# Casting most weight tiles of a streaming encoder from HBM to HBM one stage early, and loading them as bf16 images

## The chip, the cores and the metric

One Trainium2 chip, all 8 of its cores, one program on every core, each with its own two prompt sequences and one sample sequence. Nothing is exchanged between cores. The metric is the device time of the slowest core in microseconds (us), lower is better.

## The reference

Two layers, each a token mixer followed by a gated convolutional feed-forward block (FFN), then a last RMSNorm. All inputs and weights are float32 (f32); `D_MODEL` is 1024, `D_FF` 2816.

```python
def trunk_layer(x, lp, pos0, past):
    z = rmsnorm(x, lp['g_mix']) @ lp['w_in']          # (B, T, 2048)
    ...
    x = x + concatenate([o_attn, o_conv, o_gmlp, o_pool]) @ lp['w_out']
    up = rmsnorm(x, lp['g_ffn']) @ lp['w_up']         # (B, T, 5632)
    up, ffn_state = causal_dwconv(up, ffn_past, lp['ffn_conv_w'])
    gate, val = jnp.split(up, 2, axis=-1)
    x = x + (jax.nn.silu(gate) * val) @ lp['w_down']
```

Only the way in which `w_up` and `w_down` reach the cores is touched here. The matmuls take bf16 weights, so each weight has to be cast from f32 once.

## The kernel before, in words

**Units and stages.** A core's two prompts of 2048 positions are cut into eight units of 512 columns. A part is a unit in a layer; `CHAIN` lists the 16 parts in order: units 0 and 1 in layer 0, units 0 and 1 in layer 1, units 2 and 3 in layer 0, and so on. The sample sequence (32 columns) goes along as a second part of parts 0 (layer 0) and 2 (layer 1). The program has 18 stages. In stage s the mixer of part s (`mp`) and the FFN of part s - 1 (`fp`) are interleaved, so stage 0 has a mixer only. From stage 4 on the output of finished parts (`op`) is normalised and stored as well.

**Slots.** A stage is 22 up slots (`slot_up`, j = 0 to 21, line 254), one for each up tile, and 16 down slots (`slot_down`, d = 0 to 15, line 345), one for each down tile. Every engine runs the same `program()` (line 236) with its own version of each piece. So the order of the calls in these two functions is the order of the instructions in each engine's queue. There is no planner; what is late waits on a semaphore, and all that stands behind it in that engine's queue waits too.

**FFN weights.** An up tile is 128 x 2048 elements (1 MB in f32, 512 KB in bf16), a down tile 128 x 1408 (704 KB and 352 KB). The FFN tiles of a stage, numbered t = 0 to 37 (`NUT` = 22 up, `NDT` = 16 down), go through a ring of four slots, `wF` (in the trace `wsF`). `f_load(s, t)` is called three tiles ahead of the use: `self.f_load(s, j + 3)` in an up slot, `self.f_load(s, NUT + d + 3)` in a down slot; the last three calls of a stage fetch tiles 0 to 2 of the next one. For stage 1, tiles 0, 1 and 2 are fetched in stage 0 at d = 2, 4 and 8. A load waits until TensorE has used what was in the slot (`f_free`, line 1713).

**Casting stages.** `cast(i)` (line 218) is true for parts 0 and 2, so for the FFN in stages 1 and 3, which is the first use of each layer's weights. There GpSimd's `f_load` (line 1383, its DMA on line 1392) casts the f32 tile from `wu` or `wd` into the slot, and SyncE's `f_store` (line 1593, DMA on 1600) writes the slot as a bf16 image to `im_u` or `im_d` in HBM. In a casting stage `f_free` also waits for that store. In all other stages SyncE's `f_load` (line 1581, DMA on 1591) loads the image, after waiting for `f_stored`. Casting DMAs are issued by GpSimd and run on queue q0 (software); those of SyncE run on q1 (hardware).

**Mixer weights.** They work in the same way with their own ring of three slots, `wM` (`wsM`), and 12 tiles of 512 KB in bf16 per layer: GpSimd's `m_cast` (line 1373) for parts 0 and 2, so in stages 0 and 2, `m_store` to `im_m`, SyncE's `m_load` otherwise. Part 0 has its tiles 3 to 6 in the `wF` slots and 7 to 11 in the `act` buffer (activations of the FFN, free in stage 0); `first_tiles` (line 1355), called in stage 0 at j = 8, casts the latter.

**Who does what in an up slot.** TensorE makes 16 matmuls of 512 columns (line 750; the stage's first tile on lines 759 and 760), and with a sample part 16 of 32 columns. ScalarE and VectorE apply the three taps of the convolution out of PSUM (lines 794, 1276 to 1286), GpSimd adds and multiplies (line 1329), ScalarE does the silu. A down tile is 11 matmuls (line 782) for each part.

The part of `slot_up` around the change:

```python
        if s == 0 and j == 8:
            self.first_tiles()
        if j == 9:
            self.norm_rs(main, "M")
```

Of the kernel before, what the change touches and what calls it, by code (L numbers as in the profile page):

```python
# [15 lines left out]
DEPTH = 2  # L16
# [4 lines left out]
HK = NJ // 2  # L21
# [3 lines left out]
NUT = NJ  # L25
NDT = 16
NFT = NUT + NDT
NST = 16
# [189 lines left out]
def cast(i):  # L218
    return i in (0, 2)


class Engine:
# [11 lines left out]
    first_tiles = m_load = f_load = f_store = m_store = end = piece  # L234
# [19 lines left out]
    def slot_up(self, s, j, mp, fp, op):  # L254
# [40 lines left out]
        if s == 0 and j == 8:  # L295
            self.first_tiles()
        if j == 9:
            self.norm_rs(main, "M")
# [1012 lines left out]
class GpSimd(Engine):  # L1311
# [19 lines left out]
    last = None  # L1331
# [51 lines left out]
    def f_load(self, s, t):  # L1383
        c = self.c
        s, t = (s + 1, t - NFT) if t >= NFT else (s, t)
        if s > NST or not cast(s - 1):
            return
        for w in c.f_free(s, t):
            self.e.wait_ge(*w)
        l = CHAIN[s - 1][1]  # L1390
        src, n = (c.d["wu"][l * NUT + t], 2048) if t < NUT else (c.d["wd"][l * NDT + t - NUT], HK * 128)
        self.e.dma_start(out=c.f_tile(s, t)[:, 0:n], in_=src).then_inc(*c.f_sig(s, t).inc("f", s, t))

# [101 lines left out]
class SyncE(Engine):  # L1495
# [85 lines left out]
    def f_load(self, s, t):  # L1581
        c = self.c
        s, t = (s + 1, t - NFT) if t >= NFT else (s, t)
        if s > NST or cast(s - 1):
            return
        for w in c.f_free(s, t):
            self.e.wait_ge(*w)
        self.e.wait_ge(*c.f_stored(s, t))
        l = CHAIN[s - 1][1]
        src, n = (c.d["im_u"][l * NUT + t], 2048) if t < NUT else (c.d["im_d"][l * NDT + t - NUT], HK * 128)  # L1590
        self.e.dma_start(out=c.f_tile(s, t)[:, 0:n], in_=src).then_inc(*c.f_sig(s, t).inc("f", s, t))

    def f_store(self, s, t):
        c = self.c
        if not cast(s - 1):
            return
# [26 lines left out]
class Context:  # L1623
# [75 lines left out]

    def f_sig(self, s, t):  # L1700
        return (self.s.fcast if cast(s - 1) else self.s.fload)[self.fat["f", s, t] % 4]
# [7 lines left out]
    def f_stored(self, s, t):  # L1709
        s0 = 1 if CHAIN[s - 1][1] == 0 else 3  # L1710
        return self.f_st(s0, t).at("f", s0, t)

    def f_free(self, s, t):
# [5 lines left out]
        return [done] + ([self.f_st(i, k).at("f", i, k)] if cast(i - 1) else [])  # L1719
# [39 lines left out]
def emit(known):  # L1759
# [8 lines left out]
    d = {}  # L1768
# [13 lines left out]
    with ExitStack() as es:  # L1782
# [81 lines left out]
        s.fcast, s.fload, s.fstore = many("fcast", 4), many("fload", 4), many("fstore", 4)  # L1864
        s.acast, s.astore = many("acast", 5), many("astore", 5)
# [81 lines left out]
```

## Time and profile before

| | |
|---|---|
| runs of the kernel, us | 3344.66, 3014.95, 3002.8 |
| median, us | 3014.95 |
| the profiled execution, us | 3008.21 |
| its span on the slowest core (core 2), us | 3006.6 |
| spans of the eight cores, us | 2971.8 to 3006.6 |
| mean granted TensorE clock on core 2, share of full speed | 0.984 |
| TensorE matmuls busy | 2744.3 us (91%) |
| VectorE busy | 1918.0 us (64%) |
| ScalarE busy | 1558.7 us (52%) |
| GpSimd busy | 1508.1 us (50%) |
| moved by DMA | 473.00 MB |

All times are of one profiled execution on its slowest core, in microseconds from the start of the span. TensorE's first matmul of stage 1 (line 759) starts at 140.99 us and that of stage 2 at 353.30, that of stage 3 at 570.43 and that of stage 4 is at 772.15. A busy time counts instructions, a wait is the time in which an engine stood before an instruction, with what released it. Full speed of the TensorE clock is 2.4 GHz.

### The profile page before, as it was taken

How to read it: one execution, taken by the hardware profiler on the slowest of the kernel's cores; microseconds unless marked ns; L12 is line 12 of the kernel's file. 1: busy time of each engine (PE TensorE's matmuls, PEld its weight loads, DVE VectorE, ACT ScalarE, POOL GpSimd, SP SyncE). 2: the span in 40 equal slices, each digit the busy share in tenths (PEclk: the TensorE clock that was granted, in tenths of full speed). 3: DMA queues.
4: the chain of work that ended last, by engine and by line, in shares of the span. 5: the costliest groups of instructions: out<-in, count | busy, mean ns of one | idle time of the engine just before them, and what ended most of it. 6: DMA issues, size and time to landing. Idle time of an engine off the chain costs nothing.

```text
span 3006.6 us, 56101 instructions; the slowest of 8 cores (2971.8 to 3006.6 us)
## 1 busy us (share of the span) xinstructions
PE 2744.3 (91%) x14760; PEld 1271.9 (42%) x15039; DVE 1918.0 (64%) x4133; ACT 1558.7 (52%) x3240; POOL 1508.1 (50%) x1651
## 2 busy tenths in 40 slices
PE   4788898889899999999999899999999999999997
PEld 1334444434344444444444344444444344444443
DVE  3577475586576747667574765757575675757573
ACT  1465264465554646455454645546464654536462
POOL 2375364365554636455454545535465544626463
PEclk9799999999999999999999999999999999999998
DMA  9498845888745544454644644444464645444353
GB/s 194 109 203 197 186 141 124 194 199 190 220 136 177 161 132 148 133 162 137 188 146 130 188 128 161 137 151 137 148 192 119 204 133 152 137 147 139 117 177 116
DMA packets 159647, 473.00 MB, mean 157 GB/s; under 512 B 21742, under 2 KB 23408, under 8 KB 159344
## 3 DMA queue, kind: packets, MB, share of 16 engines
q1 hardware_dynamic: 143904, 421.66, 44.7%
q0 software_dynamic: 15440, 47.75, 10.6%
q8 instruction: 135, 2.21, 0.3%
q14 instruction: 168, 1.38, 0.2%
HBM read 451.96 MB, written 65.12 MB: 172 GB/s over the span
## 4 chain that ended last, share of the span: by engine, by line
PE 64%; DVE 10%; issue 8%; ACT 7%; DMA 7%; POOL 3%; SPq 1%; DVEq 0%; ACTq 0%; POOLq 0%
PE psb L750 26%; PE psb L782 14%; PE psb L585 9%; PE psb L731 7%; PE psb L622 3%; DMA wsF<-im_u 2%; DVE cc L1280 1%; DMA im_d<-wsF 1%; DVE hnF L1039 1%; ACT L794 1%; ACT cc L794 1%; POOL sq L1329 1%; ACT Pn L794 1%; ACT ct L794 1%; DVE cc L1276 1%
## 5 line engine op out<-in xcount | busy, mean ns | idle before, releaser
L750 PE MATMUL psb<-hnF,wsF 128*128 128x512 bf16 x5281 | 1206.2, 382 | 64.2 <-DMA wsF<-im_u 30.0
L750 PEld LDWEIGHTS psb<-hnF,wsF 128*128 128x128 bf16 x5376 | 518.4, 98 | 703.7 <-issue 111.7
L794 ACT ACTIVATE cc<-psb,coltS 128x512 f32<-128x512 f32 x704 | 475.7, 687 | 556.1 <-PE psb L750 485.8
L782 PE MATMUL psb<-act,wsF 128*128 128x512 bf16 x2706 | 645.3, 381 | 16.6 <-issue 3.8
L1329 POOL TENSOR_TENSOR cc<-cc,ct 128x511 f32<-128x511 f32 x352 | 447.1, 1270 | 203.0 <-DVE fhalo L1286 137.5
L1329 POOL TENSOR_TENSOR act<-cc 128x512 bf16<-128x512 f32 x352 | 462.9, 1317 | 0.1
L1276 DVE SCALAR_TENSOR_TENSOR cc<-psb,coltS,cc 128x511 f32<-128x511 f32 x352 | 262.6, 746 | 219.0 <-ACT cc L794 218.6
L782 PEld LDWEIGHTS psb<-act,wsF 128*128 128x128 bf16 x2816 | 264.8, 98 | 315.3 <-issue 24.8
L585 PE MATMUL psb<-hnM,wsM 128*128 128x512 bf16 x1562 | 375.5, 382 | 5.7 <-DVE hnM L1039 2.4
L1280 DVE SCALAR_TENSOR_TENSOR cc<-psb,coltS,cc 128x510 f32<-128x510 f32 x352 | 261.4, 743 | 62.9 <-ACT ct L794 61.7
L1278 DVE SCALAR_TENSOR_TENSOR cc<-psb,coltS,cc 128x510 f32<-128x510 f32 x352 | 263.5, 749 | 37.7 <-DVE cc L1276 1.4
L1329 POOL TENSOR_TENSOR cc<-cc,hcon 128x4 f32<-128x4 f32 x264 | 54.5, 206 | 448.4 <-DVE fhalo L1286 447.8
L1329 POOL TENSOR_TENSOR sq<-hnF 128x512 bf16<-128x512 f32 x64 | 81.2, 1270 | 330.2 <-ACT hnF L794 177.3
L794 ACT ACTIVATE ct<-psb,coltS 128x511 f32<-128x511 f32 x352 | 240.3, 683 | 0.0
L585 PEld LDWEIGHTS psb<-hnM,wsM 128*128 128x128 bf16 x1608 | 156.0, 98 | 195.9 <-issue 17.7
L794 ACT ACTIVATE cc<-cc 128x512 f32<-128x512 f32 x352 | 221.7, 630 | 22.0 <-POOL cc L1329 21.6
L731 PE MATMUL psb<-mixT,wsM 128*128 128x512 bf16 x957 | 222.4, 380 | 7.5 <-DMA wsM<-wm 6.3
L794 ACT ACTIVATE hnF<-xT 128x512 f32<-128x512 f32 x128 | 80.1, 629 | 286.9 <-DVE xT L1264 273.7
L1264 DVE TENSOR_TENSOR xT<-psb,xT 128x512 f32<-128x512 f32 x128 | 88.5, 692 | 206.2 <-PE psb L731 206.1
L1295 DVE TENSOR_TENSOR xT<-psb,xT 128x512 f32<-128x512 f32 x128 | 88.4, 690 | 185.7 <-PE psb L782 185.4
L1329 POOL TENSOR_TENSOR scr<-pp 64x526 f32<-64x526 f32 (+3 forms) x54 | 52.4, 971 | 242.3 <-ACT ast L794 85.5
L794 ACT ACTIVATE hnM<-xT 128x512 f32<-128x512 f32 x192 | 113.5, 627 | 77.0 <-DVE xT L1295 69.9
(199 smaller groups left out, 3050.0 us busy)
## 6 DMA issues: line engine op xcount, KB each, us to landing
wsF<-im_u SPq DMA_DIRECT2D x308, 512.0 KB, 4.1
wsM<-im_m SPq DMA_DIRECT2D x168, 512.0 KB, 4.0
wsF<-im_d SPq DMA_DIRECT2D x224, 352.0 KB, 3.1
wsF<-wu POOLq DMA_DIRECT2D x44, 512.0 KB, 8.0
im_u<-wsF SPq DMA_DIRECT2D x44, 512.0 KB, 7.4
xT<-x_p SPq DMA_DIRECT2D x64, 256.0 KB, 7.9
y_p<-yb SPq DMA_DIRECT2D x64, 256.0 KB, 6.1
wsF<-wd POOLq DMA_DIRECT2D x32, 352.0 KB, 7.3
```

What stands on the lines that cost most here:

```text
L585: ins = e.matmul(b[:, 0:n], lhsT=wt[:, o:o + 128], rhs=p.hnM[:, k, 0:n], start=k == 0, stop=k == 7)
L622: ins = e.matmul(b[0:nt, 0:384], lhsT=h, rhs=w, start=k == 0, stop=k == 7)
L731: ins = e.matmul(b[:, 0:n], lhsT=wt[:, o:o + 128], rhs=p.mixT[:, k, 0:n], start=q == 0, stop=q == 7)
L750: ins = e.matmul(b[:, p.sm * h * 256:p.sm * h * 256 + n], lhsT=wt[:, o:o + 128], rhs=p.hnF[:, k, 0:n], start=k == 0, stop=k == 7)
L782: ins = e.matmul(b[:, 0:n], lhsT=wt[:, k * 128:(k + 1) * 128], rhs=p.act[:, half * HK + k, 0:n], start=half == 0 and k == 0, stop=half == ...
L794: return self.e.activation(out=out, in_=in_, func=func, **kw)
L1264: e.tensor_tensor(out=p.xT[:, c, 0:n], in0=self.ps("wo", *p.id, c)[:, 0:n], in1=p.xT[:, c, 0:n], op=ALU.add).then_inc(*s.dve_x.inc("wo", * ...
L1276: e.scalar_tensor_tensor(out=c[:, 0, 1:n], in0=b0[:, 0:n - 1], scalar=tap[:, 0, j, 1:2], in1=c[:, 0, 1:n], op0=ALU.mult, op1=ALU.add).then ...
L1278: e.scalar_tensor_tensor(out=c[:, 0, 2:n], in0=b0[:, 0:n - 2], scalar=tap[:, 0, j, 0:1], in1=c[:, 0, 2:n], op0=ALU.mult, op1=ALU.add).then ...
L1280: e.scalar_tensor_tensor(out=c[:, 1, 2:n], in0=b1[:, 0:n - 2], scalar=tap[:, 1, j, 0:1], in1=c[:, 1, 2:n], op0=ALU.mult, op1=ALU.add).then ...
L1295: e.tensor_tensor(out=p.xT[:, c, 0:n], in0=self.ps("dn", *p.id, c)[:, 0:n], in1=p.xT[:, c, 0:n], op=ALU.add).then_inc(*s.dve_x.inc("dn", * ...
L1329: return self.e.tensor_tensor(out=out, in0=a, in1=b, op=op)
```

## The change

Tiles "ahead" are all 16 down tiles and 13 of the 22 up tiles of each layer (`AHEAD_UP` is 0, 1, 2, 3, 4, 6, 9, 11, 12, 14, 17, 19, 20). GpSimd casts them straight from `wu` and `wd` in HBM to `im_u` and `im_d` in HBM (`f_ahead`): for layer 0, 21 tiles in stage 0 at j = 8 and 8 in stage 1 (slots 0 to 7); for layer 1, 17 in stage 2 (slots 0 to 16) and 12 in stage 3 (slots 0 to 11). These DMAs wait for nothing. In the casting stages 1 and 3 SyncE loads these tiles as images, after a wait for a semaphore that two up tiles or four down tiles share. The other 9 up tiles (5, 7, 8, 10, 13, 15, 16, 18, 21) are cast into their slots and stored as before.

```diff
--- before.py
+++ after.py
@@ -219,6 +219,15 @@
     return i in (0, 2)
 
 
+AHEAD_UP = [0, 1, 2, 3] + [t for t in range(4, NUT) if (t + t // 4) % 2]
+AHEAD = {0: (0, AHEAD_UP + [NUT + d for d in range(8)]), 1: (0, [NUT + d for d in range(8, NDT)]),
+         2: (1, AHEAD_UP + [NUT + d for d in range(4)]), 3: (1, [NUT + d for d in range(4, NDT)])}
+
+
+def ahead(t):
+    return t >= NUT or t in AHEAD_UP
+
+
 class Engine:
 
 
@@ -231,7 +240,7 @@
     setup = fin_sq = fin_sum = fin_rs = fin_y = fin_store = x_load = state_mix = state_ffn = state_save = norm_sq = norm_sum = norm_rs = norm_hn = tables = piece
     proj_q = proj_k = conv_h = conv_c = conv_b = proj_u = gelu_u = value = value_rs = value_ln = gate = pool_in = pool_mean = pool_out = piece
     scores = exps = softmax = turn = attend = back = history = out = up = up_tail = halo = down_first = down = piece
-    first_tiles = m_load = f_load = f_store = m_store = end = piece
+    first_tiles = f_ahead = m_load = f_load = f_store = m_store = end = piece
 
     def program(self):
         parts = self.c.parts
@@ -294,6 +303,10 @@
                 self.norm_sq(p, "M", j - 4)
         if s == 0 and j == 8:
             self.first_tiles()
+            for t in AHEAD[0][1]:
+                self.f_ahead(0, t)
+        if 1 <= s < 4 and j < len(AHEAD[s][1]):
+            self.f_ahead(AHEAD[s][0], AHEAD[s][1][j])
         if j == 9:
             self.norm_rs(main, "M")
         if 10 <= j < 14:
@@ -1383,13 +1396,18 @@
     def f_load(self, s, t):
         c = self.c
         s, t = (s + 1, t - NFT) if t >= NFT else (s, t)
-        if s > NST or not cast(s - 1):
+        if s > NST or not c.f_cast(s, t):
             return
         for w in c.f_free(s, t):
             self.e.wait_ge(*w)
         l = CHAIN[s - 1][1]
         src, n = (c.d["wu"][l * NUT + t], 2048) if t < NUT else (c.d["wd"][l * NDT + t - NUT], HK * 128)
         self.e.dma_start(out=c.f_tile(s, t)[:, 0:n], in_=src).then_inc(*c.f_sig(s, t).inc("f", s, t))
+
+    def f_ahead(self, l, t):
+        c = self.c
+        dst, src, n = (c.d["im_u"][l * NUT + t], c.d["wu"][l * NUT + t], 2048) if t < NUT else (c.d["im_d"][l * NDT + t - NUT], c.d["wd"][l * NDT + t - NUT], HK * 128)
+        self.e.dma_start(out=dst, in_=src, max_dma_last_dim=n * 4).then_inc(*c.ahead_sig(l, t)[0].inc("a", l, t))
 
     def norm_sq(self, p, kind, k):
         e, s, n = self.e, self.s, p.n
@@ -1581,7 +1599,7 @@
     def f_load(self, s, t):
         c = self.c
         s, t = (s + 1, t - NFT) if t >= NFT else (s, t)
-        if s > NST or cast(s - 1):
+        if s > NST or c.f_cast(s, t):
             return
         for w in c.f_free(s, t):
             self.e.wait_ge(*w)
@@ -1592,7 +1610,7 @@
 
     def f_store(self, s, t):
         c = self.c
-        if not cast(s - 1):
+        if not c.f_cast(s, t):
             return
         l = CHAIN[s - 1][1]
         dst, n = (c.d["im_u"][l * NUT + t], 2048) if t < NUT else (c.d["im_d"][l * NDT + t - NUT], HK * 128)
@@ -1697,8 +1715,20 @@
     def f_tile(self, s, t):
         return self.m["wF"][self.fat["f", s, t] % 4]
 
+    def f_cast(self, s, t):
+
+        return cast(s - 1) and not ahead(t)
+
+    def ahead_sig(self, l, t):
+
+        if t >= NUT:
+            k = (t - NUT) // 4
+            return self.s.ahead_d[l][k], NUT + 4 * k + 3
+        k = AHEAD_UP.index(t) // 2
+        return self.s.ahead_u[l][k], AHEAD_UP[min(2 * k + 1, len(AHEAD_UP) - 1)]
+
     def f_sig(self, s, t):
-        return (self.s.fcast if cast(s - 1) else self.s.fload)[self.fat["f", s, t] % 4]
+        return (self.s.fcast if self.f_cast(s, t) else self.s.fload)[self.fat["f", s, t] % 4]
 
     def f_st(self, s, t):
         return self.s.fstore[self.fat["f", s, t] % 4]
@@ -1708,6 +1738,10 @@
 
     def f_stored(self, s, t):
         s0 = 1 if CHAIN[s - 1][1] == 0 else 3
+        if ahead(t):
+            l = CHAIN[s - 1][1]
+            sig, last = self.ahead_sig(l, t)
+            return sig.at("a", l, last)
         return self.f_st(s0, t).at("f", s0, t)
 
     def f_free(self, s, t):
@@ -1716,7 +1750,7 @@
             return [self.m_done(i, k), self.m_st(i, k).at("m", i, k)]
         y = (i - 1, final_x(i - 1))
         done = self.s.pe_ffn.at("up", *y, k, 1) if k < NUT else self.s.pe_ffn.at("dn", *y, k - NUT)
-        return [done] + ([self.f_st(i, k).at("f", i, k)] if cast(i - 1) else [])
+        return [done] + ([self.f_st(i, k).at("f", i, k)] if self.f_cast(i, k) else [])
 
     def rope_before(self, name, p):
 
@@ -1862,6 +1896,8 @@
         s.pool_mix, s.pool_ffn, s.pool_norm, s.pool_fin = (signal(n) for n in ("poolmix", "poolffn", "poolnorm", "poolfin"))
         s.mcast, s.mload, s.mstore = many("mcast", 3), many("mload", 3), many("mstore", 3)
         s.fcast, s.fload, s.fstore = many("fcast", 4), many("fload", 4), many("fstore", 4)
+        s.ahead_u = [many(f"aheadu{l}", (len(AHEAD_UP) + 1) // 2) for l in range(DEPTH)]
+        s.ahead_d = [many(f"aheadd{l}", 4) for l in range(DEPTH)]
         s.acast, s.astore = many("acast", 5), many("astore", 5)
         s.ld_tab, s.st_y, s.st_stg = many("ldtab", 2), many("sty", 4), many("ststg", 2)
         s.st_state = {k: signal("st" + k, 16) for k in ("k", "c", "p", "f")}
```

## Rows read from the trace of the kernel before

**Rows 1.** The page: TensorE's busy time, and in tenths for 40 slices of 75 us

```profile
PE 2744.3 (91%) x14760; PEld 1271.9 (42%) x15039; DVE 1918.0 (64%) x4133; ACT 1558.7 (52%) x3240; POOL 1508.1 (50%) x1651
...
PE   4788898889899999999999899999999999999997
```

**Rows 2.** Windows: length, busy PE, PEld, DVE, ACT, POOL, then clock, DMA share, GB/s

```profile
36.00:80.00 44.00, 35.79 (x209) 16.39 (x212) 27.62 (x79) 6.49 (x19) 3.95 (x8) 0.92 0.87 192
80.00:141.00 61.00, 42.37 (x295) 20.41 (x299) 32.73 (x95) 30.10 (x98) 26.23 (x38) 0.78 0.41 103
...
141.00:261.00 120.00, 99.39 (x688) 47.02 (x701) 98.96 (x262) 71.20 (x169) 69.89 (x97) 0.96 0.92 202
...
366.00:470.00 104.00, 93.52 (x473) 41.93 (x480) 74.60 (x172) 61.35 (x109) 62.24 (x72) 0.97 0.54 156
...
574.00:687.00 113.00, 95.55 (x710) 46.86 (x720) 96.98 (x258) 73.66 (x176) 74.04 (x100) 1.00 0.92 207
```

**Rows 3.** TensorE's waits, 141 to 261 us: us in total, times, longest

```profile
PE psb L750 <- DVE fhalos L1286: 6.9, 7, 1.5
...
PE psb L750 <- DMA wsF<-wu: 5.5, 3, 4.5
```

**Rows 4.** Timeline of TensorE in stage 1: start, us, form, idle before

```profile
164.91 5.28 PE L750 MATMUL psb<-hnF,wsF 128*128 128x512 bf16 x16 [4.50 <-DMA wsF<-wu]
```

**Rows 5.** Timeline of TensorE, start of stage 2

```profile
359.88 5.08 PE L750 MATMUL psb<-hnF,wsF 128*128 128x512 bf16 x16 [2.97 <-DMA wsF<-im_u]
365.68 3.61 PE L750 MATMUL psb<-hnF,wsF 128*128 128x512 bf16 x16 [0.72 <-DMA wsF<-im_u]
372.25 10.05 PE L750 MATMUL psb<-hnF,wsF 128*128 128x512 bf16 x37 [2.96 <-DMA wsF<-im_u]
```

**Rows 6.** Timeline of TensorE, start of stage 4

```profile
782.22 3.61 PE L750 MATMUL psb<-hnF,wsF 128*128 128x512 bf16 x16 [1.47 <-DMA wsF<-im_u]
789.53 8.75 PE L750 MATMUL psb<-hnF,wsF 128*128 128x512 bf16 x31 [3.70 <-DMA wsF<-im_u]
```

**Rows 7.** Timeline of SyncE's DMA issues, end of stage 1

```profile
344.05 0.61 SPq L1600 DMA_DIRECT2D im_d<-wsF  x1
355.16 0.32 SPq L1591 DMA_DIRECT2D wsF<-im_u  x1
355.57 0.39 SPq L1600 DMA_DIRECT2D im_d<-wsF  x1
360.65 0.32 SPq L1591 DMA_DIRECT2D wsF<-im_u  x1
...
366.77 0.33 SPq L1591 DMA_DIRECT2D wsF<-im_u  x1
```

**Rows 8.** TensorE's waits, 160 to 370 us and 575 to 785 us

```profile
PE psb L782 <- DMA wsF<-wd: 2.5, 3, 0.8
...
PE psb L782 <- DMA wsF<-wd: 1.1, 2, 0.8
```

**Rows 9.** DMA queues, 141 to 261 us: packets, MB, share of 16 engines

```profile
q0 software_dynamic: 2736, 9.96, 56.5%
q1 hardware_dynamic: 4003, 14.05, 34.5%
```

**Rows 10.** GpSimd's timeline in stage 0; `act` casts, us from issue to landing

```profile
36.23 2.66 POOL L1377 DMA_DIRECT2D act<-wm  x5
...
86.59 2.26 POOL L1329 TENSOR_TENSOR scr<-pp 64x526 f32<-64x526 f32 x2 [46.64 <-DVE ast L1219]
...
act<-wm POOLq DMA_DIRECT2D x5, 512.0 KB, 25.1
```

**Rows 11.** TensorE's waits, 1165 to 3006 us

```profile
PE psb L750 <- DMA wsF<-im_u: 15.0, 6, 3.9
```

**Rows 12.** TensorE's waits, 370 to 575 us

```profile
PE psb L731 <- DMA wsM<-wm: 6.3, 2, 3.3
...
PE psb L622 <- DMA wsM<-wm: 2.6, 1, 2.6
```

## The prediction

> **What bounds the kernel now.** I read the page's busy shares and its slices first. TensorE is busy for 91% of the span; of its 40 slices eight of the first nine (676 us, within stages 0 to 3) are below 9, and later only three [rows 1]. Stage 4 and later cast nothing and are touched by the change in no instruction. So whatever it does happens in the first 800 us.
>
> Next the stretches of stages 0 to 3, for the sixteen DMA engines' share [rows 2]. They are nearly full in the up phases of the two casting stages (0.92 and 0.92), idle for most of the second half of stage 0 (0.41), half busy in stage 2's up phase (0.54). That is the room into which the change moves work.
>
> Then TensorE's waits, for what the DMAs cost at present. In the up phase of stage 1 it waits 5.5 us for `wsF<-wu` and longer for VectorE's small copies (fhalos 6.9 us) [rows 3]. The worst of these stops ends at 164.91 and the 16 matmuls behind it take 5.28 us [rows 4], against 3.61 us at 2.4 GHz [rows 5]: 1.7 us more, with the granted clock lower after the stop. At the start of stage 2 three stops for `wsF<-im_u` (2.97, 0.72 and 2.96 us) stand before tiles 1, 2 and 3 [rows 5]; at the start of stage 4 two (1.47 and 3.70 us) [rows 6]. SyncE's queue tells why: each load of an up image at 355.16, 360.65 and 366.77 stands behind a store `im_d<-wsF` issued 5 to 11 us before [rows 7]; the slot can't be refilled before its down tile is stored, and the stores of a casting stage leave late. In the down phases TensorE waits another 2.5 us (stage 1) and 1.1 us (stage 3) for `wsF<-wd` [rows 8]. Everything DMA-made in stages 1 to 4, clock included, is some 28 us. The rest of TensorE's idle time there isn't the DMAs', and no change to the casts can give it back.
>
> **The change in counts.** 58 of the 76 casts become HBM to HBM, 18 stay. GpSimd issues as many DMAs as before (21 + 8 + 17 + 12 ahead, 9 + 9 in slots), SyncE too (18 stores and 58 loads for 76 stores). Bytes that land are the same. So it moves work in time; it saves none.
>
> **Price of a cast and a load.** In 141 to 261 us the software queue took 56.5% of the engines for 9.96 MB: 67.8 us, or 3.57 us for an up tile's 0.524 MB and 2.45 us for a down tile (352/512 of it). The other queue took 34.5% for 14.05 MB: 1.54 us for an up tile stored or loaded, 1.06 us for a down one [rows 9]. No row shows a cast from HBM to HBM. From below it is a cast into SBUF (3.57 us); from above a cast and a store one after the other (5.11 us); nothing excludes a little less than 3.57, as no SBUF port is written. I take 3.57, the same operation with another destination, and keep 5.11 for a rival.
>
> **Stage 0.** 13 × 3.57 + 8 × 2.45 = 66 us of casts queue up at about 40 us, behind the five `act<-wm` casts that take 25.1 us to land [rows 10]. Away go the casts of tiles 0 to 3 (14 us). Free are 0.13 × 44 + 0.59 × 61 = 42 us [rows 2]. So, with some 5 us for the first loads, about 66 - 14 + 5 - 42 = 15 us spill over into stage 1. The 21 issues at 0.53 us each (5 took 2.66 us) are 11 us of GpSimd, which then waits 46.64 us anyway [rows 10]: hidden. If that cover were gone they would cost 11 us. Behind a SyncE that now waits in stage 0 for images 0 and 1 are one store and small state saves; a save of k is awaited by GpSimd's pooling at some 90 us. Bounds for stage 0: 0 to +10 us; I take +1, since images 0 and 1 should land by 80 us.
>
> **Stage 1, up phase.** Before, 0.92 × 120 = 110 us of DMA work. Now: minus 9 casts (32 us), minus 13 stores (20 us), plus 10 loads (15 us), plus 8 down casts (20 us), plus the spill of 15 us: 108 us. It stays as full as it was. Tile 5 is the first one still cast into a slot; it is issued by GpSimd in slot 2, behind the spill and down tiles 8 and 9 in the same queue, and TensorE wants it at 141 + 5 × 5.45 = 168 us. Gone would be 5.5 + 1.7 = 7.2 us, and as much could come instead: bounds -7 to +7, taken 0, because the density is the same.
>
> **Stage 1, down phase, and the seam to stage 2.** 16 casts and 16 stores become 16 loads of 1.06 us: the DMA work drops by 39 us. GpSimd no longer stops for slots here; SyncE waits for TensorE's release of a slot and for images long there. What is late next is the ordinary load at a stage start: from 1165 us on TensorE waits 15.0 us in all for `wsF<-im_u` [rows 11], over 10 seams, so 1.5 us each. At this seam: 6.65 us of stops, and the clock after them: 16 matmuls in 5.08 for 3.61 (1.5) and 37 in 10.05 for about 8.1 (1.9). Gain 6.65 + 3.4 - 1.5 = 8.5 us (bounds 3 and 10). The `wsF<-wd` waits: 2.5 us.
>
> **Stage 2.** 17 casts, 13 × 3.57 + 4 × 2.45 = 56 us, on top of 0.54 × 104 = 56 us: 112 us in 104. One cast is issued in each slot of about 4.7 us. The loads of the stage's own up tiles are wanted three slots (14 us) after issue and land in 4 us now; twice that still hides. But the mixer's tiles of this stage are casts too, in the same software queue behind the ones ahead, from slot 14 on. TensorE already waits 6.3 + 2.6 us for them, later in the stage [rows 12]. Bounds: 0, and three mixer tiles late by one cast of 3.57 us each, +11; I take +3. The 17 issues (10 us of GpSimd, no wait before them) lie beside TensorE's work, as GpSimd is busy for 62 of 104 us there; uncovered, 10 us.
>
> **Stage 3.** Up phase: 104 us of DMA work, minus 9 casts (32), plus 12 down casts (29): 101 us, as full as before; today no stop for `wu` there. Bounds 0 to +7, taken +1. Down phase: `wd` 1.1 us goes. Seam to stage 4: 5.17 us of stops and 31 matmuls in 8.75 us for 6.8 (1.9), less 1.5: 5.6 us (bounds 2 and 7).
>
> **Sum.** -8.5 - 2.5 - 1.1 - 5.6 + 0 + 1 + 3 + 1 = -12.7 us. The profiled execution took 3008.2 us (span 3006.6); it lies 0.2% under the median shown, which has one run at 3344.66 in it and so is no better a base. 3008 - 13 = **2995 us**.
>
> **Rivals.**
> *A, the queue is too slow (slower than before).* In one software queue a slot's cast can't pass the casts ahead. If one of these costs both legs, 5.11 us (3.5 us down), stage 0's batch is 13 × 5.11 + 8 × 3.5 = 94 us, 28 us more; the spill is 43 us, tile 5 lands some 25 us later than reckoned, and with 10 us of slack TensorE stops for about 15 us. Stage 2 gets 80 us instead of 56: 24 us more in the queue when the mixer's casts come, a stop of about 15 us, with 3 us of clock. The seams still give 18. Net +15 us, 3023 us; with both stops uncovered (25 and 24 us, 3 of clock) +34, 3042. It decides as soon as the first batch is not through by about 160 us. For it: nothing in the trace shows such a copy, and 0.92 is already full. Against it: no SBUF port is written.
> The Trainium skill, HBM Reference, Specifications (TRN2), gives a core about 358 GB/s of its pair's memory. By that rule an ahead cast, which reads 1.05 MB and writes 0.52 MB there, would take an estimated 4.4 us, the first batch 81 us and the sum would come to about 3008 us. The rows of today's kernel give 3.57 us for a cast with a third less memory traffic and don't decide it.
> *B, a new wait at the seams.* Loads of images come late for another reason, such as SyncE held by a wait of the mixer, and the stops shrink only by half: +7 us on the sum, 3002 us. For it: later seams wait too. Against: only 1.5 us each.
> *C, everything DMA-made goes* and nothing comes: 28 us less 3 for the two seams, -25 us, 2983 us. For it: 9 of 18 later tiles no longer need the slot's store. Against: the density of rows 2.
>
> **How the numbers follow.** Forecast 48%, A 24% (a sixth of it beyond 3050), B 15%, C 13%. The forecast's own range by its bounds is 2978 to 3004. The range given, 2974 to 3040, takes in C, B and most of A. No more than 2% (about what a measurement of this kernel can tell from no change, 60 us) is in reach on the fast side: all DMA-made stops are 28 us; 2%. On the slow side 60 us needs A twice over: 6%. Within 2%: 92%.
>
> **What would show it.** Right: the three rows at 359.88 to 372.25 lose their stops, TensorE's start of stage 2 comes some 10 us earlier counted from its start of stage 1; DMA share about 0.8 in 80 to 141 us and about 0.5 in stage 1's down phase; no `wsF<-wd`. Wrong: ahead casts landing at over 4.5 us apart; stops of TensorE for `wsF<-wu` near tile 5; stops for `wsM<-wm` in stage 2 over 12 us; GpSimd's pooling in stage 0 starting after 87 us.

## The result, and the profile after

The changed kernel takes 1.0307 times the time of the kernel before (95% interval 1.0274 to 1.0339): slower by 3%, where about 0.4% faster was forecast. Both kernels also have slower executions, in which the cores of one die show a lower clock; the ratio leaves these out. The changed kernel's profiled execution has a span of 3097.9 us, 91.3 us over the 3006.6 us of before.

The page of the changed kernel, its first lines and the line of the costliest group (columns: busy time, mean ns of one, idle time before it, what ended most of that):

```profile
span 3097.9 us, 56322 instructions; the slowest of 8 cores (3084.1 to 3097.9 us)
...
PE   4737987887999999999999999999999999999997
...
DMA  9987489578464645444463635444464635444453
...
L763 PE MATMUL psb<-hnF,wsF 128*128 128x512 bf16 x5376 | 1232.2, 386 | 135.4 <-DMA wsF<-im_u 90.4
```

Against [rows 1] the low digits stand at the same end, in the first ten slices (before, the first nine), the third of them now a 3. In front of the up tiles' matmuls 90.4 us of idle time were ended by loads of images; the same group had 30.0 us before. From stage 4 on the slowest core loses nothing. Counted from TensorE's first matmul of each stage:

| us | stage 1 | stage 2 | stage 3 | stage 4 | the rest |
|---|---|---|---|---|---|
| before | 212.3 | 217.1 | 201.7 | 182.4 | 2052.1 |
| changed | 270.6 | 241.5 | 217.1 | 174.0 | 2053.1 |
| difference | +58.3 | +24.4 | +15.4 | -8.4 | +1.0 |

The first matmul of stage 1 starts at 141.59 us, 0.6 us later than before. These add up to the 91.3 us. These are the slowest core of each profile (core 2 before, core 7 now), and cores differ: in the profile of before stage 1 takes 208.3 to 218.5 us over the eight cores. Their medians are 214.7, 214.5, 203.6 and 180.3 us for stages 1 to 4 before, 267.3, 240.2, 218.6 and 174.0 now, so the differences hold: +52.6, +25.7, +15.0 and -6.3. The rest has 2035.7 and 2050.6 us; in the profiles of the variants below, whose code is the same there, it lies between 2027 and 2049, so most of that difference is scatter. Below, "median" means this median of eight cores.

TensorE's waits for DMAs in the changed kernel, stages 1 to 4, 141 to 1045 us (us in all, times, longest):

```profile
PE psb L763 <- DMA wsF<-im_u: 80.6, 13, 35.8
...
PE psb L763 <- DMA wsF<-wu: 19.3, 6, 5.1
...
PE psb L744 <- DMA wsM<-wm: 7.5, 2, 4.4
...
PE psb L635 <- DMA wsM<-wm: 3.1, 1, 3.1
```

They sum to 110.5 us. The same view of the kernel before, 141 to 955 us, has 14.1 us for `wsF<-im_u`, 5.5 for `wsF<-wu`, 3.5 for `wsF<-wd` and 6.3 and 2.6 for `wsM<-wm`, 32.0 in all: 78.5 us more of stops. Stage 4 lost stops; stages 1 to 3 alone had 24.7 us of them and now have 108.2. The `wsF<-wd` waits are gone, as forecast; everything else grew. Most of the rest is the clock. Windows of the changed kernel: the stages 1, 2 and 3 whole, then the end of stage 0 and the first 59 us of stage 1 (columns as in [rows 2]):

```profile
142.00:412.00 270.00, 192.73 (x1378) 92.13 (x1376) 147.68 (x379) 107.38 (x268) 100.69 (x132) 0.86 0.67 149
...
412.00:653.00 241.00, 191.76 (x1045) 86.31 (x1045) 126.49 (x306) 102.98 (x227) 105.40 (x136) 0.93 0.79 164
654.00:870.00 216.00, 187.28 (x1365) 90.86 (x1364) 138.98 (x361) 111.58 (x282) 110.59 (x145) 0.95 0.67 153
...
80.00:141.00 61.00, 43.85 (x305) 20.80 (x301) 31.60 (x94) 30.57 (x100) 23.90 (x34) 0.78 0.99 127
141.00:200.00 59.00, 16.36 (x96) 6.89 (x96) 16.47 (x49) 10.09 (x24) 9.57 (x14) 0.62 1.01 174
```

On core 2 before, TensorE was busy for 184.0, 187.3 and 179.0 us at a clock of 0.98, 0.95 and 1.00; now it is 192.7, 191.8 and 187.3 us at 0.86, 0.93 and 0.95. These differences, 21.5 us, are too large, as that trace lacks some 25 matmul records a stage. On the cores whose records are complete the busy time grew by some 4, 4 and 3 us. So 84 us of stops and some 11 us of slower matmuls make up nearly all of the 98 us by which the three stages grew. In the last two lines the DMA share is what matters: 0.99 in 80 to 141 us, where the forecast said 0.8 and the kernel before had 0.41 [rows 2], and 1.01 for 59 us more. In 59 us of stage 1 TensorE is busy for 16 us; before it was for 47.

Where it stood. TensorE's timeline in stage 1 (start, us, form, idle before):

```profile
147.97 3.61 PE L763 MATMUL psb<-hnF,wsF 128*128 128x512 bf16 x16
...
187.73 6.19 PE L763 MATMUL psb<-hnF,wsF 128*128 128x512 bf16 x16 [35.75 <-DMA wsF<-im_u]
...
213.46 5.28 PE L763 MATMUL psb<-hnF,wsF 128*128 128x512 bf16 x16 [19.15 <-DMA wsF<-im_u]
```

These are tiles 2 and 3, both images. They aren't cast late (their casts are among the first four of the batch and land at 89.6 and 100.2 us); they are loaded late. SyncE's DMA issues in the same stretch:

```profile
88.36 0.32 SPq L1609 DMA_DIRECT2D wsF<-im_u  x1
...
89.53 0.58 SPq L1609 DMA_DIRECT2D wsF<-im_u  x1
...
122.92 6.32 SPq L1529 DMA_DIRECT2D xT<-x_p  x8
...
130.57 7.80 SPq L1609 DMA_DIRECT2D wsF<-im_u  x1
138.46 4.70 SPq L1597 DMA_DIRECT2D im_m<-act  x1
...
151.29 12.29 SPq L1590 DMA_DIRECT2D wsM<-im_m  x2
...
169.11 6.55 SPq L1590 DMA_DIRECT2D wsM<-im_m  x1
...
180.69 3.84 SPq L1536 DMA_DIRECT2D tabs<-tab_p  x1
184.72 10.05 SPq L1609 DMA_DIRECT2D wsF<-im_u  x3
```

Images 0 and 1 are asked for at 88 and 90 us. Image 2 is asked for at 130.57, behind a burst of loads of `xT`; the issue alone takes 7.80 us, where it took 0.32 at 88 us. Then come mixer images, two of them 12.29 us of issuing, and image 3's load at 184.72. The kernel before has the same burst, from `xT` to `tabs` but without the load of image 2, and issues it in 13 us where this one takes 62. SyncE's issues of before, the first of `xT` and the last of the burst:

```profile
122.27 4.11 SPq L1511 DMA_DIRECT2D xT<-x_p  x8
...
133.70 1.16 SPq L1518 DMA_DIRECT2D tabs<-tab_p  x1
```

What the queues of the changed kernel did meanwhile, 120 to 160 us (first the page's lines by queue, then the issues in that stretch with the us to landing):

```profile
q0 software_dynamic: 1155, 3.65, 77.4%
q1 hardware_dynamic: 929, 1.62, 22.0%
...
wsM<-im_m SPq DMA_DIRECT2D x2, 512.0 KB, 53.0
...
wsF<-im_u SPq DMA_DIRECT2D x1, 512.0 KB, 56.9
```

The queue of casts ahead takes 77% of the sixteen engines, SyncE's queue 22%, and the load of tile 2 takes 56.9 us. The last cast of stage 0's batch lands at 192.7 us. In the kernel before, in the same 40 us:

```profile
q1 hardware_dynamic: 3262, 8.45, 68.7%
q0 software_dynamic: 332, 1.23, 21.9%
```

In stage 2 the same happens more mildly. The changed kernel in 412 to 500 us:

```profile
q0 software_dynamic: 1979, 6.21, 54.0%
q1 hardware_dynamic: 3204, 10.15, 44.6%
...
wsF<-im_u SPq DMA_DIRECT2D x15, 512.0 KB, 20.9
```

A load lands after 20.9 us there; at the start of stage 2 before (353 to 441 us) it took 3.9.

GpSimd's timeline in stage 0, which answers to [rows 10]:

```profile
40.61 6.77 POOL L1410 DMA_DIRECT2D im_u<-wu  x13
47.22 4.25 POOL L1410 DMA_DIRECT2D im_d<-wd  x8
87.42 2.25 POOL L1342 TENSOR_TENSOR scr<-pp 64x526 f32<-64x526 f32 x2 [35.95 <-DVE ast L1232]
```

The 21 issues cost 11.02 us out of an idle time of 46.64 us, of which 35.95 are left; the pooling starts 0.8 us later. That step stands: the issues cost nothing.

### The profile page after: what moved, and what is told of

It is laid out like the page before. It is cut to its first block, busy times and chain, and to the rows that moved or that the text cites. A ratio compares the mean times of both kernels' runs of the same rounds, so it can differ in the third digit from the quotient of the medians.

```text
span 3097.9 us, 56322 instructions; the slowest of 8 cores (3084.1 to 3097.9 us)
## 1 busy us (share of the span) xinstructions
PE 2784.4 (90%) x15039; PEld 1276.6 (41%) x15039; DVE 1917.2 (62%) x4133; ACT 1562.5 (50%) x3240; POOL 1504.4 (49%) x1651
## 4 chain that ended last, share of the span: by engine, by line
PE 62%; DMA 10%; DVE 10%; issue 7%; ACT 6%; SPq 3%; POOL 2%; DVEq 0%; ACTq 0%; POOLq 0%
PE psb L763 24%; PE psb L795 15%; PE psb L598 8%; PE psb L744 7%; DMA wsF<-im_u 5%; PE psb L635 2%; DMA im_u<-wsF 2%; DVE hnF L1052 1%; DVE cc L1293 1%; ACT L807 1%; ACT Pn L807 1%; DVE ast L1224 1%; DMA y_p<-yb 1%; POOL sq L1342 1%; DMA tss<-tab_s 1%
## 5 line engine op out<-in xcount | busy, mean ns | idle before, releaser
L763 PE MATMUL psb<-hnF,wsF 128*128 128x512 bf16 x5376 | 1232.2, 386 | 135.4 <-DMA wsF<-im_u 90.4
L795 PE MATMUL psb<-act,wsF 128*128 128x512 bf16 x2816 | 658.9, 381 | 3.8 <-POOL act L1342 3.2
L807 ACT ACTIVATE cc<-cc 128x512 f32<-128x512 f32 x352 | 222.4, 633 | 21.5 <-POOL cc L1342 21.2
```

The lines of the kernel that those rows point to most:

```text
L763: ins = e.matmul(b[:, p.sm * h * 256:p.sm * h * 256 + n], lhsT=wt[:, o:o + 128], rhs=p.hnF[:, k, 0:n], start=k == 0, stop=k == 7)
L795: ins = e.matmul(b[:, 0:n], lhsT=wt[:, k * 128:(k + 1) * 128], rhs=p.act[:, half * HK + k, 0:n], start=half == 0 and k == 0, stop=half == ...
L807: return self.e.activation(out=out, in_=in_, func=func, **kw)
```

## The experiments

Each starts from the changed kernel unless it says otherwise. `D(a, b)` stands for `[NUT + d for d in range(a, b)]`, down tiles a to b - 1; in the variants with other lists a tile is "ahead" if it is in its layer's list.

### One layer each: l0_only and l1_only

```diff
 l0_only
-         2: (1, AHEAD_UP + D(0, 4)), 3: (1, D(4, NDT))}
+         2: (1, []), 3: (1, [])}
 l1_only
-AHEAD = {0: (0, AHEAD_UP + D(0, 8)), 1: (0, D(8, NDT)),
+AHEAD = {0: (0, []), 1: (0, []),
```

> Only layer 0's 29 tiles are cast ahead (21 in stage 0, 8 in stage 1); layer 1 is treated as in the kernel before. Theory S (a backlog of casts in the software queue takes most of the DMA engines, and the loads of images starve beside it): each layer pays for itself, so stage 1 is 50 to 60 us longer than before, stages 2 and 3 are within 3 us of before, in all 45 to 60 us slower than before. Rival L (the losses of stages 2 and 3 are only the lateness of layer 0 handed on): stages 2 and 3 lose their 24 and 15 us here too, in all about 90 us slower.

> Only layer 1's 29 tiles are cast ahead (17 in stage 2, 12 in stage 3); layer 0 is treated as in the kernel before. Theory S: stage 1 as before, stage 2 longer by 20 to 25 us, stage 3 by about 15, the rest 5 to 7 us shorter, in all 25 to 35 us slower than before. Rival L: within 5 us of before.

Measured: layer 0 alone 1.0143 (1.0102 to 1.0185), layer 1 alone 1.0172 (1.0131 to 1.0212). The two sum to 3.15%, the change's 3.07%: each layer carries half, and neither needs the other. In l0_only stage 1 takes 264.5 us (+52.2), and stage 2 takes 206.0 (-11.1): the gain at the seam is there, where the forecast had 8.5. In l1_only stages 2 and 3 take 246.2 and 217.2 us (+29.1 and +15.5), stage 4 175.5 (-6.9; forecast 5.6). The medians say 8.4 us for stage 2 of l0_only and 7.6 for stage 4 of l1_only. So the forecast's gains at the seams are there, some 16 to 18 us; the stages in which it had 0, +3 and +1 us of cost grow by 52, 29 and 15. How far a stage's length in one profile scatters: stage 3 of l0_only, where the change is undone, took 209.0 us, 7.3 more than before (its median 203.9, 0.3 more). Theory S had the costs of stage 1 and of stage 3 right, and rival L falls. It missed the gain in stage 2 of l0_only; stage 2 of l1_only grew by more than its 20 to 25 us, and l1_only lost some 52 us by the ratio, more than its 25 to 35.

### No up tile ahead: down16

```diff
-AHEAD = {0: (0, AHEAD_UP + D(0, 8)), 1: (0, D(8, NDT)),
-         2: (1, AHEAD_UP + D(0, 4)), 3: (1, D(4, NDT))}
+AHEAD = {0: (0, D(0, NDT)), 1: (0, []),
+         2: (1, D(0, NDT)), 3: (1, [])}
```

> Only the 16 down tiles of each layer are cast ahead, all in stage 0 and in the 16 first slots of stage 2; all up tiles are cast into slots as before. Theory S: the stage 0 batch is some 50 us of casts, it is through before 125 us, when the loads of stage 1 begin; stages 1 and 3 lose their stops for down tiles and at the seams, stage 2 pays a few us; in all 3 to 15 us faster than before. Rival H (any cast from HBM to HBM beside a stage's loads costs, whatever its backlog): stage 2 alone loses 20 us, no gain in all.

Measured: 1.0036 (1.0018 to 1.0053). Stage 1 takes 219.3 us (+7.0; median 217.3, +2.6), with one long stop early in the up phase, for a tile that is cast into a slot. TensorE's timeline of down16:

```profile
175.08 6.16 PE L763 MATMUL psb<-hnF,wsF 128*128 128x512 bf16 x16 [13.15 <-DMA wsF<-wu]
```

It is again SyncE's delay: the store that frees the slot is issued at 155.67 us, and GpSimd waits 15.73 us for it before it may cast at 168.72. That stop is there on all eight cores, 8.0 to 14.1 us long; before, the longest for `wsF<-wu` in the same stretch was 1.4 to 5.7 us. Down tiles alone don't pay: the last of the batch (16 down tiles, 5.8 MB written) lands at 133.8 us, and SyncE's burst begins at 124. The gain of 3 to 15 us that was expected didn't come. Nor did rival H's loss of 20 us in stage 2, which takes 217.3 us (+0.2; median 219.4, +4.9).

This run has the cleanest measure of the disputed price, as in 90 to 120 us nothing else moves. Queues of core 0 of down16:

```profile
q0 software_dynamic: 1323, 3.31, 103.6%
...
q8 instruction: 1, 0.02, 0.2%
```

30 us for 3.31 MB written is 9.1 us per MB, or 9.4 by the engines' share (31.1 us): 4.8 to 4.9 us for an up tile, 3.3 to 3.4 for a down tile, not 3.57 and 2.45. The up tiles of the change itself cost as much: its software queue in 90 to 120 us has 76.6% for 2.52 MB, 9.1 us per MB. The price taken for the rival, 5.11, was nearer. Each MB written stands for 2 MB read, so a core moves 3 x 3.31 MB in 30 us, 331 GB/s in its memory. By the Trainium skill (HBM Reference, Specifications (TRN2)) a core of a pair has about 358 GB/s; the trace, with all eight cores at it, lies 8% below that, and that rule's estimate of 4.4 us was closer than the row used.

### Is it the price of a copy, or the memory behind it? probe and batch_sbuf

Both start from the kernel before and add transfers whose data nobody uses. probe issues in stage 0 one cast of a tile from HBM to HBM and, some 7 us later, one into SBUF, with no backlog ahead of either; batch_sbuf issues seven casts in a row (five up tiles) into SBUF.

```diff
 probe, batch_sbuf (before + )
+            if s == 0:
+                self.probe(...)
...
+    def probe(self, ...):
+        self.e.dma_start(out=dst, in_=self.c.d["wu"][...]).then_inc(...)
```

> The kernel before, with two casts of a 1 MB up tile more, each issued by GpSimd when the DMA engines are idle in stage 0: one at about 90 us from HBM to HBM, one at about 98 us from HBM into an unused SBUF tile. Theory P (the copy from HBM to HBM is the dearer one by itself): the first keeps the engines full for about 4.8 us (9.2 us per MB written, as in the run with 16 down tiles between 90 and 120 us), the second for 3.6 us or less. Rival Q (a cast costs the same wherever it lands, and only the company of other transfers differs): both within 0.3 us of each other. The time of the whole kernel within 5 us of before.

> The kernel before, with casts of five up tiles (2.6 MB of bf16) into unused SBUF, issued back to back by GpSimd at about 90 us, when the engines are idle. Theory M (what a queue full of casts from HBM to HBM pays for, 9.4 us per MB written, is the memory that two cores share: one up tile moves 1.57 MB there and back in 4.9 us, while a lone one took 3.0 us): casts into SBUF move a third less there, and with the engines full they run at 6.2 to 6.7 us per MB written. Rival N (any batch of casts is dearer than a lone one, wherever it lands): 9 us per MB here too.

Measured in probe, core 1, the queue's lines in 87 to 97 us (the cast to HBM) and 97 to 107 us (into SBUF, with two ordinary casts; columns of the issue line: KB each, us to landing):

```profile
q0 software_dynamic: 144, 0.52, 30.2%
...
im_x<-wu POOLq DMA_DIRECT2D x1, 512.0 KB, 5.2
```

```profile
q0 software_dynamic: 267, 1.01, 64.2%
...
prb<-wu POOLq DMA_DIRECT2D x1, 512.0 KB, 6.3
```

3.0 us of the engines for 0.52 MB to HBM, 5.8 us per MB; 6.42 us for 1.01 MB into SBUF, 6.4 us per MB (cores 4 and 7: 28.8% and 31.5% for the first, 6.4 and 6.2 us per MB for the second). A cast to HBM by itself is no dearer than one into SBUF, so the theory that the operation has a higher price of its own (P) falls. What is dear is many in a row on all cores. batch_sbuf, core 1, 96 to 104 us:

```profile
q0 software_dynamic: 430, 1.25, 104.8%
```

8.4 us of the engines for 1.25 MB, 6.7 us per MB (core 0: 103.4% for 1.20 MB, 6.9). The lowest is core 4 in 92 to 100 us:

```profile
q0 software_dynamic: 401, 1.47, 99.9%
```

That is 5.4 us per MB. A full queue to HBM takes 9.4, or 1.4 to 1.7 times as much; the traffic in memory is 3 to 2, 1.5 times. So rival N, 9 us for any batch, falls, and the theory of a memory limit (M) fits: reading 2 x 1.25 MB in 8 us is 312 GB/s, beside 331. Core 4 read at 367 GB/s while core 5 was only at 70.8% with 0.84 MB; in 96 to 104 us both were full and core 4 took 6.6 us per MB. That would go with a memory shared by the two, but it is one window. The batch into SBUF was also shorter (2.6 MB against 5.8). Each of the two kernels ran once, in 2999.49 and 3007.27 us.

### The split between the queues: rows_quarter

```diff
-        self.e.dma_start(out=dst, in_=src, max_dma_last_dim=n * 4)...
+        self.e.dma_start(out=dst, in_=src, max_dma_last_dim=n)...
```

The casts ahead are cut into pieces of a quarter of the size.

> The change, with each row of an ahead cast cut into four pieces (2 KB read, 1 KB written). Theory S, with engines that take turns between the two queues piece by piece: the hardware queue's share in 120 to 160 us rises from 22% to over 35%, TensorE's two stops in stage 1 (35.8 and 19.2 us) shrink by a third or more, and the kernel gets 15 us or more faster than the changed one, if a small piece isn't dearer by the byte. Rival T (the share doesn't go by pieces): share and stops as in the changed kernel, within 5 us of it or slower, where small pieces cost more.

Measured: 1.0325 (1.0285 to 1.0365), no better, where theory S had 15 us or more. The queues in 120 to 160 us:

```profile
q0 software_dynamic: 3372, 2.93, 66.1%
q1 hardware_dynamic: 1800, 3.98, 40.0%
```

SyncE's queue has 40% where it had 22%, and moves 3.98 MB where it moved 1.62. So the share hangs on the size of the pieces in the other queue: the part of S that is shown. The Trainium skill (DMA: Bandwidth & Descriptors, Queues, rings and completion order) has each engine take turns between the queues packet by packet; the direction agrees. The counts of the profile's packets (3372 to 1800) weren't equal, and no run here shows whether these are the units of the turns. The stops for `wsF<-im_u` in stage 1 fell from 54.9 to 40.4 us, by a quarter and not the third expected, but the software queue fell behind by nearly as much: `wsF<-wu` 18.2 us for 7.3, of which one of 16.5. Stage 1 took 264.3 us (median 257.3, 10 less than in the change). Dividing the engines otherwise moves the stop to another tile; the backlog stays.

### Loads asked for sooner, and past the burst: early_loads and act_queue

```diff
 early_loads
         if d == 7:
+            if s == 0:
+                self.f_load(1, 2)
+                self.f_load(1, 3)
...
-            if s == 0:
-                self.f_load(1, 2)
...
-            self.f_load(s, j + 3)
+            if (s, j) != (1, 0):
+                self.f_load(s, j + 3)
 act_queue (f_load of SyncE leaves these out, ScalarE issues them, on its own queue)
+    def by_act(self, s, t):
+        return s == 1 and 2 <= t < NUT and not self.f_cast(s, t)
```

> The change, with SyncE issuing the loads of up tiles 2 and 3 of stage 1 in stage 0, at d = 7, ahead of its wait for the sample's rows and of the eight loads of x, not at d = 8 and in slot 0 of stage 1. Theory S: these two images have been in HBM since 90 us, and the loads starve in the queue only because all of the burst after 122 us stands ahead of them; issued at about 106 us they land before 145, the stop of 35.8 us at tile 2 goes; the stops move to tile 4, whose load comes behind the burst, and are 15 to 35 us smaller in sum; 15 to 35 us faster than the changed kernel. Rival T (the images themselves are late, or the engines are simply full): the stops stay within 5 us of 55 us in all.

> The change, with the image loads of stage 1's up tiles from tile 2 on issued by ScalarE on a hardware queue of its own, so that nothing of SyncE's burst (x, mixer images and stores, rope tables) stands ahead of them. Theory S2 (what holds TensorE is SyncE's queue, in order and slowed to a quarter of the engines by the backlog of casts): the loads of tiles 2, 3 and 4 land within 15 us of their issue, the two stops of 55 us in all at tiles 2 and 3 fall under 15 us; the casts into slots (tiles 5, 7, 8) stand behind the backlog and bring stops of their own up to 25 us; 20 to 45 us faster than the changed kernel. Rival F (the engines are full, whoever asks): stops still above 40 us in all.

early_loads: 1.0292 (1.0267 to 1.0317), as slow as the change, not the gain expected. TensorE's timeline and SyncE's issues of early_loads:

```profile
215.97 5.05 PE L765 MATMUL psb<-hnF,wsF 128*128 128x512 bf16 x16 [56.02 <-DMA wsF<-im_u]
```

```profile
110.02 1.15 SPq L1611 DMA_DIRECT2D wsF<-im_u  x2
...
127.59 9.49 SPq L1599 DMA_DIRECT2D im_m<-act  x2
...
181.29 4.93 SPq L1611 DMA_DIRECT2D wsF<-im_u  x2
```

Tiles 2 and 3, asked for at 110 us, land at 125 and 132 and come without a stop. Tile 4 can be asked for only once tile 0 is used, so it stands in SyncE's queue behind the burst, leaves at 181 us, and TensorE stops once for 56.0 us instead of twice for 54.9. The sum of stops is what rival T forecast (within 5 us of 55), though not for its reason, as the first two images weren't late. What decides is the end of SyncE's burst, not when tile 2 is asked for.

act_queue: 1.0256 (1.023 to 1.0282). ScalarE issues its loads at 118, 139, 146 and 155 us, each in 0.34 us. Its queue's line for 120 to 160 us:

```profile
wsF<-im_u ACTq DMA_DIRECT2D x3, 512.0 KB, 14.2
```

A load takes 14.2 us where tile 2's took 56.9, and the stops for images in stage 1 shrink from 54.9 to 3.6 us, so rival F (the engines are full, whoever asks) falls. But the next tile in the software queue is then late. TensorE's timeline of act_queue:

```profile
162.34 5.30 PE L763 MATMUL psb<-hnF,wsF 128*128 128x512 bf16 x16 [3.63 <-DMA wsF<-im_u]
...
197.17 5.32 PE L763 MATMUL psb<-hnF,wsF 128*128 128x512 bf16 x16 [29.14 <-DMA wsF<-wu]
```

That is tile 5, the place that the prediction's rival named: with the loads out of the way the stops for casts into slots cost 32.4 us. Stage 1 is 257.3 us, 13 less than in the change, and 45 more than before; the whole gains some 15 us on the change by the ratios, where 20 to 45 were expected. Two causes in a row, then: SyncE's queue is starved, and behind it the batch itself is too long.

### How much fits: down4, fit, fit_late, and stage 2 alone

```diff
 down4:    0: (0, D(12, NDT)), 1: (0, []), 2: (1, D(12, NDT)), 3: (1, [])
 fit:      0: (0, [0, 1, 2, 3] + D(12, NDT)), 1: (0, []), 2: (1, D(12, NDT)), 3: (1, [])
 fit_late: as fit, with stage 2's four casts in slots 7 to 10 instead of 0 to 3
 l1_s2:    0: (0, []), 1: (0, []), 2: (1, AHEAD_UP + D(0, 4)), 3: (1, [])
```

> Only down tiles 12 to 15 of each layer are cast ahead (the ones whose stores hold up the first loads of the next stage), in stage 0 and in the first four slots of stage 2. Theory S: 4 x 3.3 us of casts are through by 80 us and leave no backlog; both seams lose their stops (8.5 and 5.6 us, clock included), the other stops stay; 8 to 15 us faster than before. Rival V (the stops at the seams come from the bare traffic of the down phase, not from the stores that hold the slots): stops at the seams as before, no gain.

> As the run with down tiles 12 to 15, and up tiles 0 to 3 of layer 0 cast ahead in stage 0 as well: 4 x 4.8 + 4 x 3.3 = 32 us of casts, into some 50 us in which the engines are otherwise idle. Theory S: through by 100 us; stage 1 starts with four casts and four stores less, its stops for `wu` (5.5 us and 1.7 of clock) shrink to under 3 us; 3 to 6 us faster than the run with down tiles 12 to 15 alone, 12 to 20 faster than before. Rival H (casts from HBM to HBM in stage 0 cost by themselves): stage 1 no shorter than in that run.

> Of the change only stage 2's part: 13 up and 4 down tiles of layer 1, one in each of stage 2's first 17 slots; all else as in the kernel before. With both of layer 1's parts stage 2 was 29 us longer and stage 3 15 us. Theory C (17 casts of 4.9 and 3.3 us beside 56 us of loads are 133 us of engine time in a phase of 104): stage 2 longer by 25 to 30 us again; stage 3 within 5 us of before, since it has 9 casts fewer and none added. Rival D (stage 3 is longer because of images that stage 2 left unfinished): stage 3 longer by 10 us or more here too.

> As the run with up tiles 0 to 3 of layer 0 and down tiles 12 to 15 of both layers ahead, but layer 1's four casts in slots 7 to 10 of stage 2 and not in its first four, where they met the stage's first loads and mixer casts. Theory S: the two stops for `wsF<-im_u` some 20 us into stage 2 (5.6 us) go; 3 to 7 us faster than that run. Rival W (those stops come from the mixer's casts and stores alone): within 2 us of it.

| | ahead in stage 0, us at 4.9 and 3.4 | stage 1, us (median) | stage 2 (median) | ratio |
|---|---|---|---|---|
| before | 0 | 212.3 (214.7) | 217.1 (214.5) | 1 |
| down4 | 14 | 212.9 (214.1) | 217.1 (213.9) | 0.9978 (0.9955 to 1.0) |
| fit | 33 | 210.5 (206.3) | 215.5 (212.8) | 0.9963 (0.9938 to 0.9989) |
| down16 | 54 | 219.3 (217.3) | 217.3 (219.4) | 1.0036 (1.0018 to 1.0053) |
| the change | 91 | 270.6 (267.3) | 241.5 (240.2) | 1.0307 (1.0274 to 1.0339) |
| fit_late | 33 | 208.6 (208.5) | 206.2 (207.8) | 0.9953 (0.9933 to 0.9973) |

Up to 33 us of casts in stage 0 cost stage 1 nothing; with the casts of tiles 0 to 3 gone from it, it is some 6 to 8 us shorter by the medians. At 54 us the cost begins, at 91 it is 50 to 60 us. The last `act` cast lands at 70.7 us before, and SyncE's burst begins at 122: some 50 us lie between, and that is about where it turns. Fit's batch has landed by 108.1 us, that of down16 by 133.8, that of the change by 192.7.

Down4 and fit cast the last four down tiles ahead, the ones behind whose stores the seam's loads stood [rows 7], and yet stage 2 gains little: down4 is some 7 us faster in all by the ratio, below the 8 to 15 expected, and its gain shows in stage 4 (173.7 us for 182.4). Fit has some 11 us for the 12 to 20 expected. TensorE's timeline of fit, stage 2:

```profile
372.81 5.30 PE L763 MATMUL psb<-hnF,wsF 128*128 128x512 bf16 x16 [3.00 <-DMA wsF<-im_u]
...
380.74 5.14 PE L763 MATMUL psb<-hnF,wsF 128*128 128x512 bf16 x16 [2.63 <-DMA wsF<-im_u]
```

The stops stand 20 us into the stage, beside the four casts that the variant itself issues in slots 0 to 3. Moved to slots 7 to 10 (fit_late), they leave no stop for an image there, and stage 2 takes 206.2 us, 10.9 less than before (medians: 6.7 less than before, 5.0 less than fit). This version beats both kernels: 0.9953 of before, about 14 us. The ratios don't tell it from fit (3 us between them, where rival W had within 2), so that moving the casts pays rests on the stops gone from stage 2 of one profile. It is the size that was forecast for the change, got with 8 and 4 tiles ahead instead of 29 and 29.

l1_s2, the 17 casts of stage 2 alone: 1.009 (1.0055 to 1.0124). Stage 2 takes 248.6 us (+31.5; median 243.9, +29.4), stage 3 198.0 (-3.7), stage 4 180.1. Its 17 casts are 77 us at 4.9 and 3.4; the 16 smaller ones of down16 in the same slots are 54 us and cost stage 2 up to 5. So the whole loss in stage 2 comes from the casts issued there, beside some 56 us of loads in 104, and the 15 us of stage 3 (l1_only, +15.5) from the 12 down casts issued in its own up slots.

## Why the prediction was wrong, step by step

**What stood.** Stage 0: 0.6 us later, forecast 1. GpSimd's 21 issues hidden; the pooling starts at 87.42 us, just past the 87 that was named as a sign of being wrong, at no cost. The `wsF<-wd` waits gone. DMA share in stage 1's down phase about 0.5 (0.46 in 300 to 400 us). Stage 2 of l0_only: 11.1 us gained (median 8.4), forecast 8.5 for the seam; stage 4: 6.9 (l1_only) and 8.4 (the change), forecast 5.6. (The page's slices after the ninth have two below 9, not three as the prediction reads them; nothing rests on it.)

**"Price of a cast": the first term that was mis-sized.** 3.57 us was taken for an up tile, as the same operation with another destination. In a full queue on all cores it is 4.9. The first batch is 13 x 4.9 + 8 x 3.4 = 91 us, not 66, and the spill over stage 1's start 40 us, not 15: the numbers that the rival had (94 and 43). The batch's last cast landed 52 us into the stage. The row used, 0.56 of the engines for casts into SBUF, came from a stretch in which the other queue was at work too (0.345). The runs show that the destination counts in a full queue (9.4 against 5.4 to 6.9 us per MB) and not for a lone cast.

**"Stage 1, up phase, the density is the same": the step that decided.** It added engine time of both queues and compared the sum with 120 us. That treats a load as served when it is asked for. In 120 to 160 us the backlog had 77% and SyncE's queue 22%; a load took 56.9 us. The forecast looked for a stop at tile 5, the first one cast into a slot, bounded by 7 us; the stops came at tiles 2 and 3, both images and both long cast, 54.9 us. act_queue shows that tile 5 was next (29.1 us).

**"Stage 2: a load lands in 4 us; twice that still hides."** It took 20.9 us, five times. Forecast +3 (0 to 11), measured +31.5 for those casts alone (median +29.4). The mixer casts, which bounded the estimate, give only 10.6 us of wait in stage 2 against 8.9 before; the sign named for them, over 12, didn't come. TensorE stops 22.5 us there for `wsF<-im_u`, nine times.

**Stage 3**: +1 (0 to 7) forecast, about 15 measured. TensorE stops 12.0 us for `wsF<-wu` there and runs at 0.95 of its clock; the equality of the sums (104 and 101 us) was again read as equality of the waits.

**The rival that ends slower** (24%) had the cause, the queue too slow for its batch, and the condition, a batch not through by 160 us (it was through at 192.7). It priced the stop at 15 us and 25 uncovered, only through the order within the software queue, and so ended at 3023 to 3042 us, with a sixth of its chance beyond 3050; the profiled execution took 3099.5. What it lacked is that the backlog also slows the other queue, the one from which TensorE's next tiles come. Its 15 us became 55.

**Open.** That memory shared by two cores sets the 9.4 us per MB is argued, not shown: it rests on the rates (331 and 312 GB/s), on one window of batch_sbuf and on a lone cast's 5.8, and it wasn't run with the neighbour core idle. The chip's way of dividing the engines between two queues is seen in two splits only. That the issue of one load itself takes SyncE 7.8 us was observed; why was not tested. For stages 2 and 3 the mechanism is read from landing times and stops; only the size of the batches was varied there.

## What to carry to other kernels

In this kernel, work moved early into a DMA queue cost nothing when it was through before the next burst of urgent transfers in either queue. So add its engine time at the rate of a full queue with all cores at it, and compare with the gap, not with the stage. A sum of DMA work per stretch bounds what can be hidden, but says nothing of who waits: for that, give the urgent queue only its share beside a backlog. When the gain sits in few tiles, move those and no more, and not beside a stage's first loads: here eight tiles of one layer and four of the other gave what 58 were meant to give.

## What the runs showed of the hardware

- A cast from HBM to HBM takes 5.8 us of the engines per MB written with no backlog and 9.4 in a full queue on all cores; one into SBUF 6.4 (three close together), and 5.4 to 6.9 in a full queue.
- A backlog in the software queue holds 77% of the sixteen engines against a waiting hardware queue; with pieces of a quarter of the size, 66%.
- Beside that backlog and behind its own burst, SyncE's issue of one 512 KB load took 7.80 us, of two 12.29 us, against 0.32 before the burst, so everything behind it in SyncE's program is late too; ScalarE's issues on a queue of its own took 0.34 us in the same stretch of act_queue.
- After a stop of 35.75 us the 16 matmuls behind it took 6.19 us, after one of 19.15 us 5.28 us, against 3.61; the mean granted clock was 0.62 of 2.4 GHz over 141 to 200 us, which hold the first of these stops.
